# Moving the one-time state-space setup of a decoder block from VectorE to GpSimd, and splitting its second half over three feed-forward iterations

## The chip, the cores and the metric

The kernel runs on all 8 cores of one Trainium2 chip. Each core takes one of the 8 batch rows and runs the same program; no data goes between the cores. The metric is device time in microseconds (us) of the slowest core. Each core has TensorE (PE, matmuls), VectorE (DVE), ScalarE (ACT), GpSimd (POOL) and SyncE (SP, here only a DMA queue). DMAs are issued by SP, by POOL and, after the change, by ACT too; an engine that issues a DMA does so in its own program order, between its other instructions.

## The reference

One decoder layer, per core on a sequence of 2048 tokens and 1024 channels:

```python
x = layer_norm(ALPHA*x + 0.5*swiglu(x, ffn1_w_in, ffn1_w_out), ln1)
x = layer_norm(ALPHA*x + token_mixer(x, ...), ln2)      # gated convolution || S5 state space
x = layer_norm(ALPHA*x + 0.5*swiglu(x, ffn2_w_in, ffn2_w_out), ln3)
e = (p @ ple_w_in) * sigmoid(x @ ple_w_gate)
x = layer_norm(ALPHA*x + e, ln4)

def s5_scan(u, lam_re, lam_im, log_step, b, c, d_skip):  # 32 groups, 64 states each
    dt = exp(log_step); lam_bar = exp(lam*dt)
    b_bar = ((lam_bar - 1)/lam) * b
    states[t] = lam_bar*states[t-1] + b_bar @ u[t]
    y = real(c @ states) + d_skip*u
```

Only `s5_scan`'s parameters matter for the change: from `lam`, `log_step`, `b`, `c` and `d_skip` the kernel makes, once, the constant matrices with which it later computes the scan in blocks.

## The kernel before

A core works through its sequence in two halves (`m` = 0, 1) of 1024 tokens. In each half come: transposes of x on PE (8 tiles, evacuated from PSUM alternately by ACT and DVE), the first feed-forward block (`ffn`), the mixer, the second `ffn`, and the gated embedding.

`ffn` has two stages. Stage 1 is a loop of 11 iterations `j`; each takes 256 gate and 256 up columns of the weights, and does 4 steps (`fl`, `th`) of 16 matmuls. A step fills two PSUM banks (`ba`, `bb`, out of a ring of four, `nextA`), ACT takes Silu of the first (L675), DVE multiplies with the second into `H` (L676). PE can thus run two steps ahead of ACT and DVE, no more. The weights of iteration j+3 are loaded by two DMAs on POOL's queue (`load_w`, L645) at the end of iteration j, into one of three slots. Stage 2 multiplies `H` with `WOUT` (loaded by `load_wout`, four DMAs on POOL) and does a layer norm per 128 tokens.

The S5 setup is done once, in the first `ffn` of the first half. `s5_prologue_math` is run in a recording mode: at the program's start its eager DMAs are issued on SP, after the eight loads of x: first six small ones into buffer `bSM` (L452: lam, log_step), then 80 into `bPRO` (L466: 4 of b, 64 of c, 8 of d, 4 of the convolution's), nearly all of 4-byte pieces. All other instructions are put in a list (`deferred_q`, 235 of them), and `run_deferred(DEFER_RATE)` emits ten after each step of stage 1. The list is: 4 activations on ACT (Exp, Sin); some 208 operations on [128, 16] tiles, one after the other on DVE, up to L536; 6 on [128, 256] (L542 to L547), the first that read `bPRO`; 12 on [128, 2048] (L562 to L573); one copy on ACT (`QB`, L575); 4 DMAs on SP (`QT`, L578). A buffer is waited for as a whole, whichever part of it is read, and every engine, a DMA queue too, runs strictly in its program order.

When iteration `HOOK_J` = 6 ends, the rest of the list is emitted and the hook, `s5_prologue_pe`, follows: 32 transposes on PE with 16 evacuations on ACT into `PT` (L586 to L598); 6 DVE operations on [128, 2048] (L604 to L609), two ACT copies `PPB` (L611), 4 DMAs on SP to `PPS` (L616); then eight times 4 matmuls, one DVE multiply and 4 DVE operations into `TOEP` (L620 to L632). Then `load_wout` and `load_gb` are emitted, since their memory was in use by the setup.

Of the kernel before, what the change touches and what calls it, by code (L numbers as in the profile page):

```python
# [10 lines left out]
BF16 = mybir.dt.bfloat16  # L11
# [157 lines left out]
def build_program():  # L169
# [171 lines left out]
    def tt(en, out, a, b, op, reads, writes, mark=True):  # L341
        kb.op(en, lambda e: e.tensor_tensor(out, a, b, op), reads, writes, mark)  # L342
# [97 lines left out]
        return SM[:, i, :]  # L440

    def s5_prologue_math():
        e = "dve"
        (LR, LI, LS, DT, AA, TH, MAG, ZR, ZI, T1, T2, T3, T4,
         AR, DEN, WR, WI, NR, NI, IR, II) = [T(i) for i in range(21)]
        pairs = []
        for par in range(2):
# [1 line left out]
            pairs += [(LR[sl, :], lre_d[par:32:2, :].rearrange("g n -> n g")),  # L449
                      (LI[sl, :], lim_d[par:32:2, :].rearrange("g n -> n g")),  # L450
                      (LS[sl, :], lst_d[0, par:32:2].partition_broadcast(64))]
        kb.dma("sp", pairs, writes=[bSM], slow=True, eager=True)  # L452
        pairs = []
        for par in range(2):
            sl = slice(par * 64, (par + 1) * 64)
# [43 lines left out]
        tt(e, T1, LR, LR, ALU.mult, R, W, mark=False)  # L499
        tt(e, T2, LI, LI, ALU.mult, R, W, mark=False)  # L500
        tt(e, DEN, T1, T2, ALU.add, R, W, mark=False)
        kb.op(e, lambda en: en.reciprocal(DEN, DEN), reads=R, writes=W, mark=False)
        tt(e, T1, AR, LR, ALU.mult, R, W, mark=False)
        tt(e, T2, ZI, LI, ALU.mult, R, W, mark=False)
        tt(e, T1, T1, T2, ALU.add, R, W, mark=False)
# [6 lines left out]
        tt(e, T1, L8r, L8r, ALU.mult, R, W, mark=False)  # L512
        tt(e, T2, L8i, L8i, ALU.mult, R, W, mark=False)
        tt(e, T1, T1, T2, ALU.add, R, W, mark=False)
        kb.op(e, lambda en: en.reciprocal(T1, T1), reads=R, writes=W, mark=False)
        tt(e, IR, L8r, T1, ALU.mult, R, W, mark=False)
        stt(II, L8i, -1.0, T1, ALU.mult, ALU.mult, R, W, mark=False)
        copy_op(e, A1[:, :, 0], L8r, R, W, mark=False)
        copy_op(e, A1[:, :, 1], L8r, R, W, mark=False)
        ts(e, A2[:, :, 0], L8i, -1.0, None, ALU.mult, None, R, W, mark=False)  # L520
# [49 lines left out]
        tt(e, QNr, QNr, TA4, ALU.subtract, R3_, W3_, mark=False)  # L570
        tt(e, QNi, pw_b(PWF, 1), bc_b(Cre), ALU.mult, R3_, W3_, mark=False)
        tt(e, TA4, pw_b(PWF, 0), bc_b(Cim), ALU.mult, R3_, W3_, mark=False)
        stt(QNi, QNi, -1.0, TA4, ALU.mult, ALU.subtract, R3_, W3_, mark=True)  # L573
        QB = view(OFF["S5C"], BF16, [16, 2, 128])
        copy_op("act", QB, QN, R3_, W3_)  # L575
        for par in range(2):
# [1 line left out]
                kb.dma("sp", [(QT[ri * 64:(ri + 1) * 64, par:32:2, :], QB[par * 64:(par + 1) * 64, :, ri, :])],  # L578
                       reads=[bPRO], writes=[bS5C])

    def s5_prologue_pe():
        e = "dve"
        R3_, W3_ = [bSM, bPRO, bS5C], [bPRO, bS5C]
        IR, II = T(19), T(20)
        parts = int(os.environ.get("KDBG_HOOKPARTS", "7"))
        for bk in range(8 if parts & 1 else 0):  # L586
            b = nextA()
            for gpl in range(2):
                gp = 2 * bk + gpl
                for ri in range(2):  # L590
                    c0 = (gpl * 2 + ri) * 128
                    kb.op("pe", lambda en: en.transpose(PS[b][:, c0:c0 + 128], PN[:, gp, ri, :], IDF),
                          reads=[bPRO, bMISC], writes=[bPS[b]], mark=(gpl == 1 and ri == 1))
            for gpl in range(2):
                gp = 2 * bk + gpl
                copy_op("act", PT[:, 2 * gp:2 * gp + 2, :, :],
                        PS[b][:, gpl * 256:(gpl + 1) * 256].rearrange("p (ri par n) -> p par ri n", ri=2, par=2),
                        [bPS[b]], [bS5C])  # L598
        if not parts & 2:
            return  # L600
        irb = IR.unsqueeze(2).broadcast_to([128, 16, 128])
        iib = II.unsqueeze(2).broadcast_to([128, 16, 128])
        Pr, Pi = PN[:, :, 0, :], PN[:, :, 1, :]
        tt(e, TA, Pr, irb, ALU.mult, R3_, W3_, mark=False)  # L604
        tt(e, TB, Pi, iib, ALU.mult, R3_, W3_, mark=False)
        tt(e, TA, TA, TB, ALU.subtract, R3_, W3_, mark=False)
        tt(e, TB, Pi, irb, ALU.mult, R3_, W3_, mark=False)
        tt(e, Pr, Pr, iib, ALU.mult, R3_, W3_, mark=False)
        tt(e, Pi, TB, Pr, ALU.add, R3_, W3_, mark=True)  # L609
        PPB = view(OFF["R2"] + 16 * KBY, BF16, [16, 2, 128])  # L610
        copy_op("act", PPB[:, :, 0, :], TA, R3_, W3_)  # L611
        copy_op("act", PPB[:, :, 1, :], Pi, R3_, W3_)
        PPS = view(OFF["R2"] + 32 * KBY, BF16, [32, 128])
        for par in range(2):
            for ri in range(2):
                kb.dma("sp", [(PPS[ri * 64:(ri + 1) * 64, par:32:2, :], PPB[par * 64:(par + 1) * 64, :, ri, :])],  # L616
                       reads=[bS5C], writes=[bPRO])
        if not parts & 4:
            return
        for bk in range(8):  # L620
            b = nextA()
            for gl in range(4):
                g = 4 * bk + gl
                gp, par = g // 2, g % 2
                sl = slice(par * 64, (par + 1) * 64)
                o = PS[b][:, gl * 128:(gl + 1) * 128]
                mm(o, PPS[:, g, :], QT[:, g, :], True, True, [bPRO, bS5C], [bPS[b]], gl == 3)
            tt(e, TMASK, PS[b][:], MASK4, ALU.mult, [bPS[b], bMISC], [bPRO], mark=False)
            for gl in range(4):
                g = 4 * bk + gl  # L630
                stt(TOEP[:, g, :], IDF, DSK[:, g:g + 1], TMASK[:, gl * 128:(gl + 1) * 128],
                    ALU.mult, ALU.add, [bPRO, bMISC], [bS5C], mark=(gl == 3))  # L632

    def ffn(wi_d, wo_d, ln_idx, hook=None):
        if hook is None:
            load_gb(ln_idx)
        wo_v = wo_d.rearrange("(kt p) n -> p kt n", p=128)
        wi_v = wi_d.rearrange("(kt p) c -> p kt c", p=128)
        slots = {}

        def load_w(j):
            sl = next_slot()
            slots[j] = sl
            wsv = WS[sl].rearrange("p (k c) -> p k c", k=8)
            kb.dma("pool", [(wsv[:, :, 0:256], wi_v[:, :, 256 * j:256 * j + 256]),  # L645
                            (wsv[:, :, 256:512], wi_v[:, :, DFF + 256 * j:DFF + 256 * j + 256])],
                   writes=[bWS[sl]])

        for j in range(3):
            load_w(j)  # L650
        def load_wout():
            kb.handoff(r2_users, bWOUT)
            for ci, (a, b_) in enumerate(WCH):
                kb.dma("pool", [(WOUT[:, a:b_, :], wo_v[:, a:b_, :])], writes=[bWOUT[ci]])

        if hook is None:
            load_wout()
        kb.handoff(r1_users, [bH[f][th] for f in range(NF) for th in range(2)])
        for j in range(11):
            sl = slots[j]  # L660
            wsv = WS[sl].rearrange("p (k c) -> p k c", k=8)
            for fl in range(2):
                f = 2 * j + fl
                for th in range(2):
                    ba, bb = nextA(), nextA()
                    xr = [bXT[4 * th + i] for i in range(4)]
                    for k in range(8):
                        mm(PS[ba][:], wsv[:, k, fl * 128:(fl + 1) * 128], XT[:, k, th * 512:(th + 1) * 512],
                           k == 0, k == 7, [bWS[sl]] + xr, [bPS[ba]], k == 7)
                    for k in range(8):  # L670
                        mm(PS[bb][:], wsv[:, k, 256 + fl * 128:256 + (fl + 1) * 128],
                           XT[:, k, th * 512:(th + 1) * 512],
                           k == 0, k == 7, [bWS[sl]] + xr, [bPS[bb]], k == 7)
                    ti = next_tmp()
                    act(TMPA[ti], PS[ba][:], AF.Silu, [bPS[ba]], [bTMPA[ti]])  # L675
                    tt("dve", H[:, f, th * 512:(th + 1) * 512], TMPA[ti], PS[bb][:], ALU.mult,  # L676
                       [bTMPA[ti], bPS[bb]], [bH[f][th]])
                    if hook is not None:
                        kb.run_deferred(DEFER_RATE)
            if j + 3 < 11:  # L680
                load_w(j + 3)
            if hook is not None and j == HOOK_J:
                kb.run_deferred(100000)
                hook()
                load_wout()
                kb.handoff([bPRO], [bGB])
                load_gb(ln_idx)
        hs = [bH[f][th] for f in range(NF) for th in range(2)]
        for s in range(8):
            banks = [nextB(), nextB()]  # L690
            for hf in range(2):
                for k in range(NF):
                    mm(PS[banks[hf]][:], H[:, k, s * 128:(s + 1) * 128], WOUT[:, k, hf * 512:(hf + 1) * 512],
                       k == 0, k == NF - 1, [bH[k][s // 4], bWOUT[chunk_of(k)]], [bPS[banks[hf]]],
                       k == NF - 1)
            ln(s, [(PS[banks[0]][:], bPS[banks[0]]), (PS[banks[1]][:], bPS[banks[1]])], 2 * ALPHA, EPS4)
            if s > 0:
                transposes_tile(s - 1)
        transposes_tile(7)
        return hs + bWOUT  # L700
# [301 lines left out]
    s5_prologue_math()  # L1002
    kb.defer = False
    n_def = len(kb.deferred_q)
    HOOK_J = 6
    DEFER_RATE = (n_def + 4 * (HOOK_J + 1) - 1) // (4 * (HOOK_J + 1)) + 1
    if STAGE == -2:
        kb.run_deferred(100000)
    if STAGE == -2:
# [68 lines left out]
```

## Time and profile before

| | us |
|---|---|
| the runs shown | 2344.96, 2470.59, 2473.34 (median 2470.59) |
| the profiled execution, its own time | 2338.6 |
| its span, slowest core (core 3) | 2337.5 |
| span of the other cores | 2299.2 to 2336.6 |

All times of rows below are microseconds from the span's start on core 3. The span and the execution's own time differ by 1.1 us. The profiled execution stands 0.3% under the lowest of the runs and 5.3% under their median.

### The profile page before, as it was taken

The numbers are of one execution on the slowest core, as the hardware profiler recorded it, in microseconds if no ns is written. First come the engines' busy times: TensorE is split into PE (matmuls) and PEld (weight loads), VectorE is DVE, ScalarE is ACT, GpSimd is POOL, SyncE is SP. The second block draws the span as 40 slices with busy tenths as digits, with TensorE's granted clock in tenths as the row PEclk, the third lists the DMA queues.
The fourth block names the chain that finished last, engine by engine and source line by source line (L and its number), as shares of the span: only waits on it lengthen the run. The fifth ranks groups of instructions, "written<-read, shape, count | busy, mean of one in ns | idle before, by whom it ended". The sixth has DMA issues, their size and how long they took to land.

```text
span 2337.5 us, 22183 instructions; the slowest of 8 cores (2299.2 to 2337.5 us)
## 1 busy us (share of the span) xinstructions
PE 1551.3 (66%) x7200; PEld 737.4 (32%) x7200; DVE 847.7 (36%) x1806; ACT 448.7 (19%) x649; POOL 473.6 (20%) x338
## 2 busy tenths in 40 slices
PE   4933189783079648999443899967029847999562
PEld 2411034331044323444212344423014323444320
DVE  1615423315724521124243122424744541123244
ACT  1201111111032211111142111111023221111133
POOL 1100002410012440114233010422003151003323
PEclk7976589886589969999676999978569978999776
DMA  8982080192045079600426951074007019620301
GB/s 129 67 50 36 18 135 1 28 121 25 0 49 49 1 97 139 80 1 1 94 78 127 153 72 19 1 113 53 9 18 71 9 22 171 88 37 1 81 27 45
DMA packets 288177, 135.18 MB, mean 58 GB/s; under 512 B 161344, under 2 KB 267840, under 8 KB 287808
## 3 DMA queue, kind: packets, MB, share of 16 engines
q0 software_dynamic: 180928, 101.72, 33.9%
q1 hardware_dynamic: 107136, 32.04, 7.2%
q8 instruction: 60, 0.98, 0.2%
q14 instruction: 53, 0.43, 0.1%
HBM read 222.87 MB, written 8.39 MB: 99 GB/s over the span
## 4 chain that ended last, share of the span: by engine, by line
PE 42%; DVE 18%; DMA 14%; ACT 7%; SPq 7%; issue 6%; POOL 4%; DVEq 1%; ACTq 0%; POOLq 0%
PE ps L332 41%; DVE arena L342 9%; DMA arena<-ffn_w_in 8%; SPq L141 7%; DVE arena L351 5%; ACT arena L360 4%; POOL arena L342 4%; DMA arena<-arena 2%; DVE arena L412 2%; ACT L360 2%; DMA arena<-ple_w_in 2%; ACT arena L337 1%; DMA arena<-mix_w_in 1%; DVEq L80 1%; PE ps L396 1%
## 5 line engine op out<-in xcount | busy, mean ns | idle before, releaser
L332 PE MATMUL ps<-arena 128*128 128x512 bf16 (+2 forms) x6496 | 1444.7, 387 | 552.5 <-DMA arena<-arena 221.9
L332 PEld LDWEIGHTS ps<-arena 128*128 128x128 bf16 (+1 forms) x6496 | 642.8, 102 | 1340.4 <-issue 662.5
L342 POOL TENSOR_TENSOR arena<-arena 128x1024 f32<-128x1024 f32 x128 | 300.2, 2345 | 735.5 <-ACT arena L360 726.1
L342 DVE TENSOR_TENSOR arena<-arena 128x16 f32<-128x16 f32 (+8 forms) x696 | 280.5, 403 | 162.4 <-DMA arena<-conv_b 43.7
L360 ACT ACTIVATE arena<-ps 128x512 f32<-128x512 f32 (+1 forms) x320 | 189.1, 597 | 701.7 <-PE ps L332 685.2
L342 DVE TENSOR_TENSOR arena<-arena,ps 128x512 bf16<-128x512 f32 x176 | 120.9, 687 | 513.9 <-PE ps L332 481.8
L396 PE MATMUL ps<-arena 128*128 128x128 f32 x512 | 89.3, 335 | 163.8 <-POOL arena L342 115.2
L342 DVE TENSOR_TENSOR arena<-ps,arena 128x512 f32<-128x512 f32 (+1 forms) x136 | 89.7, 687 | 291.8 <-PE ps L332 135.0
L143 POOL DMA_DIRECT2D arena<-ffn_w_in x88 | 77.6, 892 | 577.2 <-PE ps L332 471.5
L360 ACT ACTIVATE arena<-arena 128x1024 f32<-128x1024 f32 (+2 forms) x140 | 109.1, 779 | 378.8 <-DVE arena L351 349.5
L143 POOL DMA_DIRECT2D arena<-mix_w_in x44 | 38.9, 892 | 468.2 <-PE ps L332 413.9
L396 PEld LDWEIGHTS ps<-arena 128*128 128x128 f32 x512 | 73.8, 174 | 185.3 <-issue 184.1
L337 ACT ACTIVATE arena<-ps 128x512 bf16<-128x512 f32 (+3 forms) x136 | 78.3, 578 | 239.9 <-PE ps L332 104.7
L360 ACT ACT_TABLE_LOAD x47 | 60.3, 1283 | 315.2 <-DVE arena L351 192.6
L351 DVE SCALAR_TENSOR_TENSOR arena<-arena 128x1 f32<-128x1 f32 (+3 forms) x226 | 102.4, 453 | 33.1 <-ACT arena L360 12.0
L339 DVE CAST arena<-ps 128x512 bf16<-128x512 f32 x76 | 52.4, 691 | 171.0 <-ACT arena L337 91.9
L351 DVE SCALAR_TENSOR_TENSOR arena<-arena,ps 128x512 f32<-128x512 f32 x96 | 65.7, 684 | 125.3 <-PE ps L332 120.4
L412 DVE BATCH_NORM_STATS2 arena<-arena 128x6 f32<-128x512 f32 x128 | 88.8, 694 | 14.3 <-DVE arena L351 1.4
L337 ACT ACTIVATE arena<-arena 128x4096 bf16<-128x4096 f32 (+1 forms) x5 | 14.7, 2934 | 238.4 <-DVE arena L339 151.5
L339 DVE COPY arena<-ps 128x512 f32<-128x512 f32 (+1 forms) x12 | 8.3, 691 | 75.4 <-ACT arena L337 54.9
L422 DVE RECIPROCAL arena<-arena 128x1 f32<-128x1 f32 x64 | 10.5, 164 | 59.5 <-ACT arena L360 59.5
L143 POOL DMA_DIRECT2D arena<-ffn_w_out x16 | 13.6, 880 | 76.6 <-DVE arena L351 76.6
(35 smaller groups left out, 130.0 us busy)
## 6 DMA issues: line engine op xcount, KB each, us to landing
arena<-ffn_w_in POOLq DMA_DIRECT2D x88, 512.0 KB, 12.0
arena<-ffn_w_out POOLq DMA_DIRECT2D x8, 1536.0 KB, 28.4
arena<-ffn_w_out POOLq DMA_DIRECT2D x8, 1280.0 KB, 41.6
arena<-x SPq DMA_DIRECT2D x16, 512.0 KB, 5.7
arena<-mix_w_in POOLq DMA_DIRECT2D x32, 256.0 KB, 5.2
out<-arena SPq DMA_DIRECT2D x16, 512.0 KB, 2.6
arena<-arena SPq DMA_DIRECT2D x16, 256.0 KB, 3.2
arena<-ln_g SPq DMA_DIRECT2D x8, 512.0 KB, 5.7
```

The lines of the kernel that those rows point to most:

```text
L80: E.h.wait_ge(sem, val)
L141: Q.h.dma_start(out=o, in_=i, allow_slow_non_contiguous=True).then_inc(ds.h, 16)
L143: Q.h.dma_start(out=o, in_=i).then_inc(ds.h, 16)
L332: kb.op("pe", lambda e: e.matmul(out, lhsT=lhsT, rhs=rhs, start=start, stop=stop), reads, writes, mark)
L337: kb.op("act", lambda e: e.activation(out=out, in_=in_, func=AF.Copy), reads, writes, mark)
L339: kb.op(en, lambda e: e.tensor_copy(out, in_), reads, writes, mark)
L342: kb.op(en, lambda e: e.tensor_tensor(out, a, b, op), reads, writes, mark)
L351: kb.op("dve", lambda e: e.scalar_tensor_tensor(out=out, in0=in0, scalar=scalar, in1=in1, op0=op0, op1=op1), reads, writes, mark)
L360: kb.op("act", lambda e: e.activation(out=out, in_=in_, func=func, **kw), reads, writes, mark)
L396: kb.op("pe", lambda e: e.transpose(PS[b][:, kk * 128:(kk + 1) * 128], X[:, s, k * 128:(k + 1) * 128], IDF), reads=[bX[s], bMISC], writes= ...
L412: kb.op("dve", lambda e: e.bn_stats(STATS[:, sl, hf, :], xs), reads=[bX[s]], writes=[bST[sl]], mark=False)
L422: kb.op("dve", lambda e: e.reciprocal(SDS[sl], SDS[sl]), reads=[bST[sl]], writes=[bST[sl]], mark=False)
```

## The change

The operations of `s5_prologue_math` and the six big ones of the hook go from DVE to POOL (`e = "pool"`). The two reciprocals stay on DVE. The two scalar_tensor_tensor operations become a tensor_scalar and a tensor_tensor each, so the list has 237 entries. The six `bSM` DMAs go from SP's to ACT's queue. The list is emitted from iteration 1 on, 13 a step, and `HOOK_J` is 5: the transposes, the six big operations, the `PPB` copies and the `PPS` DMAs (`hook(1)`) come after iteration 5, and the `TOEP` part (`hook(2)`, on DVE as before), `load_wout` and `load_gb` after iteration 7.

```diff
     def s5_prologue_math():
-        e = "dve"
+        e = "pool"
...
-        kb.dma("sp", pairs, writes=[bSM], slow=True, eager=True)
+        kb.dma("act", pairs, writes=[bSM], slow=True, eager=True)
...
-        kb.op(e, lambda en: en.reciprocal(DEN, DEN), reads=R, writes=W, mark=False)
+        kb.op("dve", lambda en: en.reciprocal(DEN, DEN), reads=R, writes=W)
...
-        kb.op(e, lambda en: en.reciprocal(T1, T1), reads=R, writes=W, mark=False)
+        kb.op("dve", lambda en: en.reciprocal(T1, T1), reads=R, writes=W)
         tt(e, IR, L8r, T1, ALU.mult, R, W, mark=False)
-        stt(II, L8i, -1.0, T1, ALU.mult, ALU.mult, R, W, mark=False)
+        ts(e, II, L8i, -1.0, None, ALU.mult, None, R, W)
+        tt(e, II, II, T1, ALU.mult, R, W)
...
-        stt(QNi, QNi, -1.0, TA4, ALU.mult, ALU.subtract, R3_, W3_, mark=True)
+        ts(e, QNi, QNi, -1.0, None, ALU.mult, None, R3_, W3_)
+        tt(e, QNi, QNi, TA4, ALU.subtract, R3_, W3_)
...
-    def s5_prologue_pe():
-        e = "dve"
+    def s5_prologue_pe(which=3):
+        e = "pool"
...
+        if which & 1:
+            hook_a_math()
+        if not which & 2:
+            return
+        hook_b()
+
+    def hook_a_math():
+        e = "pool"
...
+            tt(e, TA, Pr, irb, ALU.mult, R3_, W3_, mark=False)
+            tt(e, TB, Pi, iib, ALU.mult, R3_, W3_, mark=False)
+            tt(e, TA, TA, TB, ALU.subtract, R3_, W3_, mark=False)
+            tt(e, TB, Pi, irb, ALU.mult, R3_, W3_, mark=False)
+            tt(e, Pr, Pr, iib, ALU.mult, R3_, W3_, mark=False)
+            tt(e, Pi, TB, Pr, ALU.add, R3_, W3_, mark=True)
...
-                    if hook is not None:
+                    if hook is not None and j >= 1:
                         kb.run_deferred(DEFER_RATE)
             if j + 3 < 11:
                 load_w(j + 3)
             if hook is not None and j == HOOK_J:
                 kb.run_deferred(100000)
-                hook()
+                hook(1)
+            if hook is not None and j == HOOK_J + 2:
+                hook(2)
                 load_wout()
...
-    HOOK_J = 6
-    DEFER_RATE = (n_def + 4 * (HOOK_J + 1) - 1) // (4 * (HOOK_J + 1)) + 1
+    HOOK_J = 5
+    DEFER_RATE = (n_def + 4 * HOOK_J - 1) // (4 * HOOK_J) + 1
```

## Rows read from the trace of the kernel before

**Rows 1.** The page's first line.
```profile
span 2337.5 us, 22183 instructions; the slowest of 8 cores (2299.2 to 2337.5 us)
```
**Rows 2.** Waits, 0 to 450 us: who waited for whom; total us, times, longest.
```profile
PE ps L332 <- DVE arena L342: 64.3, 2, 45.9
...
PE ps L332 <- DMA arena<-arena: 34.0, 1, 34.0
...
PE ps L332 <- ACT arena L360: 21.9, 1, 21.9
```
**Rows 3.** Timeline of SP's queue, 0 to 180 us: start, us of issuing, transfer.
```profile
5.19 1.45 SPq L141 DMA_DIRECT2D arena<-ssm_lam_re  x1
...
39.73 4.55 SPq L141 DMA_DIRECT2D arena<-ssm_b_re  x1
```
**Rows 4.** Timeline of all engines, 0 to 120 us (idle before, releaser).
```profile
21.21 0.60 ACT L337 ACTIVATE arena<-ps 128x512 bf16<-128x512 f32 x1 [1.92 <-PE ps L396]
...
26.28 12.85 PE L332 MATMUL ps<-arena 128*128 128x512 bf16 x48 [4.31 <-DMA arena<-ffn_w_in]
...
55.94 1.28 ACT L360 ACT_TABLE_LOAD   x1 [25.39 <-DMA arena<-ssm_log_step]
...
61.00 59.19 PE L332 MATMUL ps<-arena 128*128 128x512 bf16 x264 [21.86 <-ACT arena L360]
```
**Rows 5.** Timeline of POOL, 60 to 180 us: the last weight load.
```profile
136.28 1.75 POOL L143 DMA_DIRECT2D arena<-ffn_w_in  x2 [12.07 <-PE ps L332]
```
**Rows 6.** Windows: the stretch's busy us by engine; last clock, DMA share, GB/s.
```profile
100.00:137.00 37.00, 37.00 (x173) 16.77 (x172) 22.35 (x102) 6.24 (x11) 4.22 (x5) 1.00 1.05 88
```
**Rows 7.** Timeline, 130 to 200 us: SP's queue with no weights in flight.
```profile
148.97 0.66 SPq L141 DMA_DIRECT2D arena<-ssm_c_im  x1
...
163.45 2.15 SPq L141 DMA_DIRECT2D arena<-ssm_c_im  x1
```
**Rows 8.** Timeline, 172 to 300 us: the big operations and the hook.
```profile
174.73 7.86 DVE L342 TENSOR_TENSOR arena<-arena 128x256 f32<-128x256 f32 x8 [43.66 <-DMA arena<-conv_b]
...
207.04 3.62 ACT L337 ACTIVATE arena<-arena 128x4096 bf16<-128x4096 f32 x1 [72.24 <-DVE arena L351]
...
230.78 7.52 ACT L337 ACTIVATE arena<-ps 128x256 bf16<-128x256 f32 x16 [13.04 <-DMA arena<-arena]
...
238.55 14.27 DVE L342 TENSOR_TENSOR arena<-arena 128x2048 f32<-128x2048 f32 x6 [19.09 <-ACT arena L337]
252.91 3.91 ACT L337 ACTIVATE arena<-arena 128x2048 bf16<-128x2048 f32 x2 [14.60 <-DVE arena L342]
269.74 0.58 PE L332 MATMUL ps<-arena 128*128 128x128 bf16 x4 [34.01 <-DMA arena<-arena]
...
293.76 6.41 PE L332 MATMUL ps<-arena 128*128 128x128 bf16 x24 [2.83 <-DVE arena L351]
...
297.58 2.51 POOL L143 DMA_DIRECT2D arena<-ffn_w_out  x3 [76.63 <-DVE arena L351]
```
**Rows 9.** Groups by form, POOL, 0 to 450 us: busy us, mean ns, idle before.
```profile
L342 POOL TENSOR_TENSOR arena<-arena 128x1024 f32<-128x1024 f32 x14 | 32.9, 2348 | 102.8 <-ACT arena L360 101.7
...
L372 POOL TENSOR_SCALAR_AFFINE_SELECT arena<-arena 128x512 f32<-128x512 f32 x1 | 0.8, 847 | 0.1
L369 POOL TENSOR_SCALAR_AFFINE_SELECT arena<-arena 128x128 f32<-128x128 f32 x1 | 0.3, 292 | 2.1 <-DVE arena L368 2.1
```
**Rows 10.** The chain that ended last, 0 to 500 us: start, us, what.
```profile
344.85 25.26 PE ps L332 x108
...
377.07 2.36 POOL arena L342
379.57 2.35 POOL arena L342
...
406.25 9.51 PE ps L332 x44
```
**Rows 11.** The tile ffn_w_out, 0 to 400 us: issue to landing of its four DMAs.
```profile
DMA to landing us min/median/max: 17.2/28.8/39.2
```

More of the change, by code:

```diff
@@ L585, in s5_prologue_pe @@
         parts = int(os.environ.get("KDBG_HOOKPARTS", "7"))
-        for bk in range(8 if parts & 1 else 0):
+        for bk in range(8 if (parts & 1 and which & 1) else 0):
             b = nextA()
@@ L600, in s5_prologue_pe @@
             return
[L601 to L609, printed above, removed]
@@ L610, in s5_prologue_pe @@
-        PPB = view(OFF["R2"] + 16 * KBY, BF16, [16, 2, 128])
-        copy_op("act", PPB[:, :, 0, :], TA, R3_, W3_)
-        copy_op("act", PPB[:, :, 1, :], Pi, R3_, W3_)
-        PPS = view(OFF["R2"] + 32 * KBY, BF16, [32, 128])
[L614 to L619, printed above, removed]
+        PPS = view(OFF["R2"] + 32 * KBY, BF16, [32, 128])
@@ new lines, in s5_prologue_pe @@
+        PPB = view(OFF["R2"] + 16 * KBY, BF16, [16, 2, 128])
+        if which & 1:
[5 more added lines that the diff above has]
+        e = "pool"
+        R3_, W3_ = [bSM, bPRO, bS5C], [bPRO, bS5C]
+        IR, II = T(19), T(20)
+        PPS = view(OFF["R2"] + 32 * KBY, BF16, [32, 128])
+        if True:
+            irb = IR.unsqueeze(2).broadcast_to([128, 16, 128])
+            iib = II.unsqueeze(2).broadcast_to([128, 16, 128])
+            Pr, Pi = PN[:, :, 0, :], PN[:, :, 1, :]
+            tt(e, TA, Pr, irb, ALU.mult, R3_, W3_, mark=False)
[4 more added lines that the diff above has]
+            tt(e, Pi, TB, Pr, ALU.add, R3_, W3_, mark=True)
+            PPB = view(OFF["R2"] + 16 * KBY, BF16, [16, 2, 128])
+            copy_op("act", PPB[:, :, 0, :], TA, R3_, W3_)
+            copy_op("act", PPB[:, :, 1, :], Pi, R3_, W3_)
+            PPS = view(OFF["R2"] + 32 * KBY, BF16, [32, 128])
+            for par in range(2):
+                for ri in range(2):
+                    kb.dma("sp", [(PPS[ri * 64:(ri + 1) * 64, par:32:2, :], PPB[par * 64:(par + 1) * 64, :, ri, :])],
+                           reads=[bS5C], writes=[bPRO])
@@ L620, in s5_prologue_pe, with hook_b @@
+    def hook_b():
+        e = "dve"
+        R3_, W3_ = [bSM, bPRO, bS5C], [bPRO, bS5C]
+        PPS = view(OFF["R2"] + 32 * KBY, BF16, [32, 128])
         for bk in range(8):
```

## The prediction

> **What bounds the kernel now.** I read the stretch that the change touches, the first feed-forward block of the first half; all later stages run the same instructions. The waits come first. In the 450 us at the start PE stands for 21.9 us behind ACT, for 64.3 us behind DVE and for 34.0 us behind the hook's DMAs [rows 2]: the setup, not the matmuls, sets the time of this block.
>
> The timeline then shows what is behind each of them. SP's queue is busy with the six `bSM` DMAs from 5.19 to 39.73 [rows 3]; their last piece releases ACT's Exp only at 55.94, ACT stands in front of its Silus until then, and PE, which began at 26.28, resumes at 61.00 [rows 4]. Iterations 1 to 5 are clean, 13.8 us each (12.07 idle and 1.75 of issuing between two weight loads on POOL) [rows 5]; that puts the start of iteration 1 at 136.28 - 5 x 13.82 = 67.2. At 131 (174.73 - 43.66) DVE meets the first instruction that reads `bPRO` and stands for 43.66 us until the 80th DMA has landed at 174.7; PE runs dry at about 137. Then the big DVE operations go on to 207.0, `QB` takes ACT 3.6, the four `QT` DMAs end at 230.8, the `PT` copies at 238.6, the six big operations at 252.9, and the `TOEP` part keeps PE from 269.74 to 293.76 [rows 8]. Stage 2 begins at 370.1 - 9.5 = 360.6: the chain has 108 matmuls there, of which the last 44 belong to stage 2 (44 take 9.51) [rows 10]. So whatever moves 360.6 moves the end. By the same rows an iteration right after a stall takes 25.26 - 9.51 = 15.75, that is 1.9 more than a clean one.
>
> **The start.** ACT now issues the six DMAs before its first evacuation. They took SP 34.5 us [rows 3]; on ACT they begin at about 1 us, but share the engines with the loads of x and SP's own stream. From below ACT is free at 36, from above at 56 (five of SP's next issues, 4.55 for the first, in between); I take 42, nearer to the row. PE has two tiles transposed by then and waits; six more take about 10 (all eight were evacuated by 21.8 while x was still arriving [rows 4]), so the matmuls begin at 52 instead of 26.3. The 21.9 us stall in iteration 0 is gone, because the setup starts in iteration 1. Iteration 0 ends at 52 + 15.8 = 68, against 67.2: removed stall and new delay cancel.
>
> **When `bPRO` is complete.** SP starts its 80 DMAs at 5.19 rather than at 39.73. If issuing were the limit, they would land 34.5 earlier, at 140. But between 100 and 137 us, with weights and small pieces together, the DMA share is 1.05 [rows 6]: the engines are full, and the six DMAs are still in them, from another queue. Then the end stays, at up to 177. I take it to stay, with one correction: the weight load at 136.28 [rows 5] falls away, since POOL is stuck (below). Up to 148.97 SP issued six beside that load; without weights it issues 17 in 14.5 us, 0.9 each [rows 7], so 14 in the same 12.7 us. Eight at 0.9 are 7: 167. The Trainium skill says the same outright (DMA: Bandwidth & Descriptors, Issuing engines are not separate DMA queues): all issuers end on the same 16 engines, and several of them save only issuing time. No trace here shows a DMA on ACT's queue; by that rule 140 is out.
>
> **The small operations on POOL.** 207 of the first 213 entries are POOL's (4 are ACT's, 2 DVE's), each waiting for the one before. No 16-column operation of POOL is in the trace. From below: the two affine selects give (847 - 292)/384 = 1.45 ns a column and 0.10 us fixed [rows 9]; with 16 columns at 2.3 ns and the 0.14 between two POOL operations (377.07 + 2.36 to 379.57) [rows 10] that is 0.28, DVE's own pace. From above: 128 columns of two inputs, 0.10 + 0.28 + 0.14 = 0.52. I take 0.38, nearer to the affine select with its gap (0.43) than to the floor. They start when iteration 1's first step has been through ACT and the Exp and Sin: 68 + 3.5 + 4.4 = 76. So 76 + 207 x 0.38 + 4 x 1.76 for the weight loads between them = 162, with the ends 141 and 191. Queued behind them on POOL are just those loads (each two iterations early, so 20 to 25 us late does no harm) and, on DVE, the two reciprocals: DVE stands for POOL at the end of iteration 2 for some 14 us, PE loses about 9. That costs nothing, because PE runs into the wait below anyway.
>
> **From there to stage 2.** The first operation on `bPRO` starts at the later of 167 and 162. Then, with POOL's 2.35 us at 1024 columns [rows 9] as 4.70 at 2048 and 0.14 between:
> - six on 256 columns, 0.59 + 0.14 each, 4.4; twelve at 4.84, 58.1; the tensor_scalar, one input at 1.45 ns, 3.2: together 65.6, where DVE had 32. End 232.6.
> - `QB` on ACT 3.6: 236.2. It is emitted behind the second step of iteration 5, so ACT stands before it all the time, and PE stops at the end of iteration 5, as it stopped before behind DVE. The cover that a freed DVE should give is gone, because ACT is as necessary to a step.
> - The four `QT` DMAs, 210.7 to 230.8 before: 20.1, and the `PT` copies with their tail 7.8 [rows 8]: 264.1. The weights of iteration 8 are queued on POOL behind all this and go out at about 233, early enough.
> - The hook's six operations on POOL, 6 x 4.84 = 29.0, where DVE had 14.3; `PPB` 3.9 [rows 8]: 297.0. `PPB` again stands in ACT's queue ahead of iteration 6's Silus, so PE does two of that iteration's steps in these 29 us and no more.
> - The other half of iteration 6 and iteration 7: 6.9 + 13.8 + 1.9 = 22.6, under which the `PPS` DMAs (12.9 before, PE waiting) are hidden: 319.6.
> - The `TOEP` part holds PE for 24.6, as before: 344.2. Then iterations 8 to 10: 41.4 + 1.9 = 43.3: 387.5.
>
> `load_wout` goes out at about 347 (3.8 after the last `TOEP` matmul [rows 8]) and took at most 39.2 [rows 11]: 386.6, just in time; PE's wait for iteration 10's weights, 7.5 in the old run, goes, as these are now issued ahead of `WOUT`.
>
> Stage 2 then begins at 387.5 instead of 360.6, **26.9 us later**. Against the profiled execution's own 2338.6 that gives 2365.5. The shown median, 2470.6, is 5.3% above that execution, whose span [rows 1] agrees with the lowest run; the forecast is for an execution like the profiled one.
>
> What is uncertain about the 18 big operations is their broadcast operands, which POOL has nowhere in this trace; on DVE broadcast and plain ones cost the same (14.27/6 = 2.38 [rows 8]). From below one input's 1.45 ns a column would give 3.2 each, 30 us less in all; from above two inputs at 1.45 each, 6.1, 22 more. I keep the plain POOL row, which is of the same operation. The skill has 4497 ns for one tensor_tensor of 2048 columns (GPSIMD Engine Reference, Performance versus the Vector engine); by it the sum would be 4 us lower, an estimate.
>
> **The rivals.**
> 1. POOL's small operations decide (slower). From a pitch of 0.41 on, POOL's list ends after `bPRO`; each further 0.1 costs 21 us. At 0.52 the list ends at 191: stage 2 at 411, total 2390; at 0.6, 2406. For it: POOL's fixed cost with a semaphore between dependent operations is only bounded here. Against: the affine select of 128 columns takes 0.29. Chance 0.27.
> 2. The `bSM` DMAs on ACT free SP's stream, `bPRO` lands at 140, and POOL keeps DVE's pitch (no slowdown). The big operations start at 141, stage 2 at 361.5: 2339, no change. Against it the DMA share of 1.05. Chance 0.13.
> 3. ACT is held until the end of its stream, at 60 or more. Everything on POOL starts 18 later and its list ends at 180: total 2378. Chance 0.07.
> 4. POOL takes the big ones at 3.2 us, together with rival 2's early start: 2309, about 1% faster. Beyond 2% faster would need DVE's own 2.3. Chance 0.03.
>
> The forecast keeps 0.50. What a measurement of this kernel can tell from no change is about 2%, 47 us, so 2292 and 2385. Slower than 2385 are most of rival 1 (0.22), the forecast with the dear big operations (26.9 + 22; 0.07) and a little of rival 3 (0.02): 0.31. Faster than 2292: 0.03. The rest, 0.66, lies within. The range goes from rival 2's 2339, rounded down, to rival 1 with part of the dear operations, 2390 + 28: 2338 to 2418.
>
> **What would show it.** First `ffn` matmul near 52, ACT standing before its first evacuation until about 42. SP's last small DMA near 167. POOL: [128, 16] operations at 0.38 start to start, [128, 2048] at 4.8. ACT idle some 85 us before `QB`, released by POOL. Stage 2 near 387. DVE much less busy in the first 250 us, to no use. Wrong would be: `bPRO` well before 160, a pitch of 0.5 or more, PE running during POOL's big operations, or a wait for `WOUT` in stage 2.

## The result, and the profile after

| | us, median of 32 runs each |
|---|---|
| before | 2349.7 (lowest 2337.2) |
| after | 2361.5 (lowest 2349.5) |
| ratio, after to before | 1.006, 95% interval 1.0042 to 1.0077 |

The change makes the kernel slower by 0.6%, 14 us. The forecast was 26.9 us slower, 2366 with a range of 2338 to 2418. The ratio leaves out the executions in the chip's slower state; two of the three runs shown ahead of the prediction were such, which is why their median, 2470.6, lay 5% above the medians here.

The page of the changed kernel, its first line and the row of busy time (engine, us, share, instructions): DVE has lost 79 us of work, POOL has gained 128, and the span is longer than in [rows 1].

```profile
span 2357.8 us, 22193 instructions; the slowest of 8 cores (2306.1 to 2357.8 us)
...
PE 1538.4 (65%) x7200; PEld 733.4 (31%) x7200; DVE 768.8 (33%) x1576; ACT 449.0 (19%) x649; POOL 601.2 (26%) x570
```

The profiled core is another one than before, so the places in the block are compared by the medians over the eight cores, read from the two traces (us from the start of each core's span):

| | before | after | difference |
|---|---|---|---|
| first matmul of the feed-forward block | 26.4 | 49.9 | +23.5 |
| small operations end | 130.4 | 157.1 | |
| first operation on `bPRO` | 171.3 | 159.8 | -11.5 |
| `QB` starts | 203.7 | 219.0 | +15.3 |
| the hook's six operations start | 234.7 | 247.7 | +13.0 |
| `PPB` ends | 253.0 | 275.8 | +22.8 |
| first layer norm of stage 2 | 362.1 | 373.9 | +11.8 |

So 11.5 us are gained up to the first operation on `bPRO`, 26.8 lost on the big operations of the list, 2.3 gained up to the hook, 9.8 lost on its six operations, 11.0 gained behind them: +11.8.

That this equals the difference of the two medians in the first table is in part chance. At the end of the span the medians over the cores of these two executions are 2316.8 and 2338.3, 21.5 apart, so 9.7 come from behind the first layer norm, where both kernels run the same instructions. That stretch took 1956 to 1972 in the thirteen profiled executions of this document, in no order of the kernels (before 1956.0, after 1965.7, the changed kernel once more 1966.6). The 0.6% rests on the timed runs, the 11.8 on the block.

On the profiled cores the block shows it as follows.

ACT's timeline at the start (start, us, what, idle before): six issues fill ACT from 1 to 44 us, and its first evacuation comes at 45 (before: at 7.5 and, the last, at 21.21 [rows 4]).

```profile
1.06 0.74 ACTq L141 DMA_DIRECT2D arena<-ssm_lam_re  x1
...
26.93 17.16 ACTq L141 DMA_DIRECT2D arena<-ssm_log_step  x1
44.17 1.28 ACT L337 ACT_TABLE_LOAD   x1 [44.17 <-issue]
45.47 1.09 ACT L337 ACTIVATE arena<-ps 128x512 bf16<-128x512 f32 x2
```

The timeline of all engines up to 130 us. Matmuls start at 53.65 and no longer stop in iteration 0 (before: [rows 4]); iteration 0 ends at 68.17, where POOL loads the next weights. POOL's list starts at 74.93. The first reciprocal keeps DVE waiting for POOL for 14.63 us, PE for 7.80.

```profile
53.65 50.24 PE L332 MATMUL ps<-arena 128*128 128x512 bf16 x232
...
68.17 1.76 POOL L143 DMA_DIRECT2D arena<-ffn_w_in  x2 [58.67 <-PE ps L332]
...
74.93 2.03 POOL L342 TENSOR_TENSOR arena<-arena 128x16 f32<-128x16 f32 x6 [2.44 <-ACT arena L360]
...
110.68 0.25 DVE L502 RECIPROCAL arena<-arena 128x16 f32<-128x16 f32 x1 [14.63 <-POOL arena L342]
...
111.68 5.42 PE L332 MATMUL ps<-arena 128*128 128x512 bf16 x16 [7.80 <-DVE arena L342]
```

The same view from 130 us on. 52 small operations in 19.65 us are 0.378 each. The big ones run from 160.85 to 219.98, and ACT has then stood 80.30 us before `QB`; the 16 `PT` copies end at 250, POOL's six take 24.12 (DVE: 14.27 [rows 8]), and ACT stands before `PPB` for another 24.49.

```profile
137.16 19.65 POOL L342 TENSOR_TENSOR arena<-arena 128x16 f32<-128x16 f32 x52
...
160.85 48.97 POOL L342 TENSOR_TENSOR arena<-arena 128x256 f32<-128x256 f32 x17 [0.21 <-POOL arena L339]
209.98 5.36 POOL L346 TENSOR_SCALAR arena<-arena 128x2048 f32<-128x2048 f32 x1 [0.16 <-POOL arena L342]
215.49 4.49 POOL L342 TENSOR_TENSOR arena<-arena 128x2048 f32<-128x2048 f32 x1
219.93 1.84 POOL L143 DMA_DIRECT2D arena<-ffn_w_in  x2
220.08 3.62 ACT L337 ACTIVATE arena<-arena 128x4096 bf16<-128x4096 f32 x1 [80.30 <-POOL arena L342]
...
242.66 7.54 ACT L337 ACTIVATE arena<-ps 128x256 bf16<-128x256 f32 x16 [17.99 <-DMA arena<-arena]
...
247.48 7.54 PE L332 MATMUL ps<-arena 128*128 128x512 bf16 x32
250.47 24.12 POOL L342 TENSOR_TENSOR arena<-arena 128x2048 f32<-128x2048 f32 x6 [28.70 <-ACT arena L337]
274.69 3.91 ACT L337 ACTIVATE arena<-arena 128x2048 bf16<-128x2048 f32 x2 [24.49 <-POOL arena L342]
```

PE's two steps of iteration 6 are the 32 matmuls at 247.48; the other two steps and iteration 7 follow from 279.23. PE's own timeline then has `TOEP` and, in one piece from 325.60, iterations 8 to 10 and stage 2 without a wait for weights:

```profile
279.23 22.76 PE L332 MATMUL ps<-arena 128*128 128x512 bf16 x100 [24.20 <-ACT arena L360]
305.14 0.38 PE L332 MATMUL ps<-arena 128*128 128x128 bf16 x4 [3.15 <-DVE arena L351]
...
325.60 63.16 PE L332 MATMUL ps<-arena 128*128 128x128 bf16 x284 [2.84 <-DVE arena L351]
```

The waits (0 to 450 us; total, times, longest) have changed hands. In [rows 2] PE stood for DVE; now ACT stands for POOL, and PE for ACT:

```profile
ACT arena L337 <- POOL arena L342: 104.8, 2, 80.3
...
PE ps L594 <- ACT arena L360: 76.7, 1, 76.7
```

### The profile page after: what moved, and what is told of

Read it like the earlier page. It is cut to its first block, busy times and chain, and to the rows that moved or that the text cites. A ratio compares the mean times of both kernels' runs of the same rounds, so it can differ in the third digit from the quotient of the medians.

```text
span 2357.8 us, 22193 instructions; the slowest of 8 cores (2306.1 to 2357.8 us)
## 1 busy us (share of the span) xinstructions
PE 1538.4 (65%) x7200; PEld 733.4 (31%) x7200; DVE 768.8 (33%) x1576; ACT 449.0 (19%) x649; POOL 601.2 (26%) x570
## 4 chain that ended last, share of the span: by engine, by line
PE 44%; DVE 16%; DMA 12%; POOL 10%; ACT 7%; issue 7%; ACTq 2%; DVEq 1%; POOLq 0%; SPq 0%
PE ps L332 43%; POOL arena L342 9%; DVE arena L342 7%; DMA arena<-ffn_w_in 7%; DVE arena L351 5%; ACT arena L360 4%; DVE arena L412 2%; ACT L360 2%; DMA arena<-ple_w_in 2%; DMA arena<-arena 2%; ACTq L141 2%; DMA arena<-mix_w_in 1%; ACT arena L337 1%; PE ps L396 1%; DVEq L80 1%
## 5 line engine op out<-in xcount | busy, mean ns | idle before, releaser
L342 POOL TENSOR_TENSOR arena<-arena 128x16 f32<-128x16 f32 (+3 forms) x324 | 414.4, 1279 | 786.8 <-ACT arena L360 718.3
L342 DVE TENSOR_TENSOR arena<-arena 128x1 f32<-128x1 f32 (+8 forms) x502 | 207.6, 414 | 53.9 <-DVE arena L342 2.1
L396 PE MATMUL ps<-arena 128*128 128x128 f32 x512 | 85.7, 327 | 196.7 <-POOL arena L342 117.4
L594 PE MATMUL ps<-arena 128*128 128x128 f32 x32 | 7.6, 425 | 92.4 <-ACT arena L360 76.7
```

Of the source, the lines that this page charges most:

```text
L396: kb.op("pe", lambda e: e.transpose(PS[b][:, kk * 128:(kk + 1) * 128], X[:, s, k * 128:(k + 1) * 128], IDF), reads=[bX[s], bMISC], writes= ...
```

## The experiments

The theory behind the prediction: stage 2 starts when the chain from the first operation on `bPRO` (the later of the 80 DMAs and the small list) through the big operations, `QB`, `QT`, `PT`, the six, `PPB` and `TOEP` is done, and each operation of that chain counts at the pace of its engine. The rivals: the engine of the big operations does not matter; the small list on POOL alone is the limit; ACT's issuing at the start goes to the end. The table has the medians over the cores in each profiled execution (us), and the ratio of the timed runs to those of the kernel before on the same chip. e1 to e4 ran on one chip, e5 to e7 on a second, e8 to e11 on a third; the kernel before has one profile only, that of the first row, so a difference in us to it can hold a difference of chips or of executions too.

| | first matmul | small list ends | `bPRO` landed | `QB` starts | first layer norm | ratio to before, interval |
|---|---|---|---|---|---|---|
| before | 26.4 | 130.4 | 171.2 | 203.7 | 362.1 | 1 |
| after | 49.9 | 157.1 | 158.0 | 219.0 | 373.9 | 1.006, 1.0042 to 1.0077 |
| e9_after_again | 46.9 | 153.9 | 166.5 | 225.9 | 381.8 | 1.0061, 1.0034 to 1.0088 |
| e1_big_on_dve | 47.6 | 154.5 | 168.4 | 202.2 | 342.5 | 0.9898, 0.9839 to 0.9957 |
| e2_small_on_dve | 48.1 | 136.8 | 166.9 | 226.7 | 380.7 | 1.0063, 1.0033 to 1.0094 |
| e3_bsm_on_sp | 27.5 | 150.8 | 172.7 | 232.1 | 385.6 | 1.0073, 1.0051 to 1.0095 |
| e4_no_split | 46.6 | 153.7 | 167.6 | 226.9 | 410.0 | 1.0201, 1.0145 to 1.0258 |
| e5_before_light_c | 27.5 | 132.1 | 78.9 | 164.6 | 329.5 | 0.979, 0.9755 to 0.9825 |
| e6_after_light_c | 47.2 | 154.4 | 76.7 | 213.8 | 368.5 | none |
| e7_own_buffers | 46.9 | 154.1 | 165.4 | 199.1 | 322.6 | 0.9806, 0.9762 to 0.9851 |
| e8_before_own_buffers | 27.4 | 131.6 | 179.3 | 211.7 | 349.6 | 0.9931, 0.9899 to 0.9962 |
| e10_c_by_pe | 27.4 | 132.0 | 70.2 | 164.5 | 306.8 | 0.9725, 0.9672 to 0.9778 |
| e11_c_by_pe_split | 27.4 | 148.7 | 85.7 | 181.2 | 289.5 | 0.9645, 0.9611 to 0.9679 |

**Big operations back on DVE.**

```diff
+        e = "dve"                       # from the six operations on 256 columns on
         R2_, W2_ = [bSM, bPRO], [bPRO]
...
     def hook_a_math():
-        e = "pool"
+        e = "dve"
```

> The changed kernel with its 25 big setup operations (the six on 256 columns, the thirteen on 2048 of the first part, the six of the hook) back on DVE; the small ones stay on POOL. Theory (the pace of the big operations sets stage 2's start): from the end of POOL's list (about 160) the first nineteen take 34 us instead of the 59 measured on POOL, the hook's six 14.3 instead of 24.1, so stage 2 starts about 35 us earlier than in the changed kernel (near 335 to 340) and the kernel is some 20 us faster than before, ratio 0.990 to 0.993. Rival (ACT and PE are held by something else there, the engine of the big operations does not matter): no difference to the changed kernel, ratio 1.006.

DVE's timeline of this run: nineteen operations from 172.68 to 206.24, six in 14.27.

```profile
172.68 7.87 DVE L342 TENSOR_TENSOR arena<-arena 128x256 f32<-128x256 f32 x8 [34.69 <-DMA arena<-conv_b]
...
181.06 21.45 DVE L342 TENSOR_TENSOR arena<-arena 128x2048 f32<-128x2048 f32 x9
202.61 1.23 DVE L346 TENSOR_SCALAR arena<-arena 128x2048 f32<-128x2048 f32 x1
203.95 2.29 DVE L342 TENSOR_TENSOR arena<-arena 128x2048 f32<-128x2048 f32 x1
...
230.51 14.27 DVE L342 TENSOR_TENSOR arena<-arena 128x2048 f32<-128x2048 f32 x6 [18.62 <-ACT arena L337]
```

Against e4_no_split, which has the changed kernel's start and ran on the same chip, `QB` starts 24.7 us earlier with `bPRO` landed within 1 us; against the changed kernel the ratio falls from 1.006 to 0.990, as the theory has it. The rival that the engine does not matter is out: this is where the change loses. What is left of the change is then a gain of about 1%.

**Small operations back on DVE.**

```diff
     def s5_prologue_math():
-        e = "pool"
+        e = "dve"
...
+        e = "pool"                      # from the six operations on 256 columns on
         R2_, W2_ = [bSM, bPRO], [bPRO]
```

> The changed kernel with the 207 small setup operations back on DVE, the big ones on POOL. In the changed kernel bPRO landed at 158.7 and POOL's small list ended at 160.7, so both ends nearly meet. Theory (the small pieces' stream is right behind POOL's list): the first big operation starts when bPRO lands, 155 to 166, and stage 2's start moves by -5 to +5 us. Rival (POOL's small list alone was the limit): DVE ends its list near 125 and stage 2 starts 20 to 30 us earlier, ratio 0.995 or less.

The list ends 17 us earlier than in e4_no_split (136.8 against 153.7), and `QB` starts at 226.7, where that run had 226.9: nothing. Both wait for `bPRO`, at 167. The small list on POOL costs nothing, because it is hidden under the stream of small pieces, and it gains nothing either.

**The six DMAs back on SP.**

```diff
-        kb.dma("act", pairs, writes=[bSM], slow=True, eager=True)
+        kb.dma("sp", pairs, writes=[bSM], slow=True, eager=True)
```

> The changed kernel with the six bSM DMAs back on SP's queue. Both theories: ACT is free at once and the first matmul of the feed-forward block is at 26 instead of 53.6; PE stands in iteration 1 for the Exp until about 56. Theory (the same pieces pass through the same 16 DMA engines, so bPRO lands no earlier): POOL's list ends near 146, but bPRO lands at 160 to 167 and stage 2 moves by 0 to +7 us. Rival (ACT's 44 us of issuing go straight to the end): POOL's list starts 15 us earlier and stage 2 with it, ratio 1.000.

ACT's and POOL's timelines: Exp waits for the last of the six, as before, and POOL, done with its list at 149, waits 27.47 us for the last of the 80.

```profile
58.41 1.28 ACT L360 ACT_TABLE_LOAD   x1 [12.54 <-DMA arena<-ssm_log_step]
```

```profile
148.73 0.20 POOL L339 COPY arena<-arena 128x16 f32<-128x16 f32 x1
176.40 48.97 POOL L342 TENSOR_TENSOR arena<-arena 128x256 f32<-128x256 f32 x17 [27.47 <-DMA arena<-conv_b]
```

The first matmul comes 19 us earlier and `bPRO` 5 us later than in e4_no_split (167 to 168 in e1, e2 and e4, all on this chip); `QB` follows `bPRO`. ACT's 44 us at the start cost nothing at the end.

**No split.**

```diff
-            if hook is not None and j == HOOK_J + 2:
+            if hook is not None and j == HOOK_J:
                 hook(2)
```

> The changed kernel with both halves of the hook after iteration 5 (and the loads of WOUT and of the layer norm's constants with them). Theory (the split hides the four PPS DMAs under half of iteration 6 and iteration 7): PE waits for them, 13 to 21 us, and loses the two steps of iteration 6 that it now does beside POOL's six operations, so stage 2 starts 15 to 25 us later, ratio 1.012 to 1.017. Rival (these DMAs are hidden anyway): no difference to the changed kernel, ratio 1.006.

The split is worth more than expected: 29 us by the first layer norm against e2_small_on_dve, on the same chip, and 28 against e9_after_again, on another; both start `QB` within about 1 us of this run. PE stands from the transposes until the `PPS` DMAs have landed, 43.8 us (POOL's six operations and `PPB` fall into them), and then a second time, for weights that are issued behind `WOUT` (issued at 324.59): I had counted only the first. Waits and timeline:

```profile
PE ps L332 <- DMA arena<-arena: 43.8, 1, 43.8
```

```profile
324.59 3.44 POOL L143 DMA_DIRECT2D arena<-ffn_w_out  x4 [45.03 <-DVE arena L351]
...
376.12 44.24 PE L332 MATMUL ps<-arena 128*128 128x512 bf16 x196 [11.39 <-DMA arena<-ffn_w_in]
```

**A lighter c, in both kernels.** Four DMAs of 64-byte pieces take the place of 64 of 4-byte pieces; c's values then lie in another order in `GBs` than the computation wants.

```diff
-            for gp in range(16):
-                pairs += [(GBs[sl, 2, gp, :], cre_d[2 * gp + par].rearrange("i n -> n i")),
-                          (GBs[sl, 3, gp, :], cim_d[2 * gp + par].rearrange("i n -> n i"))]
+            for ci, cd in ((2, cre_d), (3, cim_d)):
+                cv = cd.rearrange("g i (a b) -> g (i a) b", a=4)
+                pairs.append((GBs[sl, ci, :, :], cv[par:32:2].rearrange("g n j -> n g j")))
```

> The kernel before with the 64 DMAs of c (4-byte pieces) replaced by 4 of 64-byte pieces; the values of c land in a wrong order, so the scan's output is not the reference's, the instructions after it are the same. Theory: bPRO lands by about 75, DVE's wait of 43.7 us and PE's of 45.9 are gone, stage 2 starts 40 to 46 us earlier, ratio 0.980 to 0.983. Rival (DVE's own list or something else sets that time): less than 20 us, ratio over 0.991.

> The changed kernel with the same 4 DMAs for c (values in a wrong order). Theory (POOL's small list is by now as late as bPRO and hides it): POOL's list still ends at 150 to 160 and stage 2 starts 0 to 10 us earlier than in the changed kernel, ratio 1.002 to 1.006. Rival (the stream of small pieces is still the limit): 40 us earlier, ratio 0.990.

In the kernel before, `bPRO` lands at 79 and DVE goes from its list into the big operations without a wait, at 131.88 on the profiled core:

```profile
131.53 0.18 DVE L339 COPY arena<-arena 128x16 f32<-128x16 f32 x1
131.88 7.86 DVE L342 TENSOR_TENSOR arena<-arena 128x256 f32<-128x256 f32 x8 [0.17 <-DVE arena L339]
```

By the medians the big operations start 39 us earlier than before, the first layer norm 33 us, less than the 40 to 46 expected. The timed runs are 2.1% faster (interval 1.75 to 2.45), a little more than expected; why the 2.1%, 49 us, is more than the 33 of the block isn't shown, as there is no profile of the kernel before on this chip. In the changed kernel, `bPRO` lands at 77, but the big operations start at 154.6, when POOL's list ends; the first layer norm comes 5 to 13 us earlier than in the two profiled executions of the changed kernel. Its timed runs give no ratio, so the size of that gain stays open. The same stream of DMAs that holds up DVE's list for 41 us is nearly hidden by POOL's slower one.

**The changed kernel once more.**

> The changed kernel itself, once more, on one chip with the three kernels below. Its profiled execution had bPRO landed at 158 (median of the cores) and POOL's small list ended at 157, while four kernels with the same start and the same 80 DMAs had bPRO at 165 to 173. Theory (bPRO is as a rule the later of the two): the first operation on bPRO starts at 158 to 170, right when bPRO lands, in any case not before POOL's list ends at 154 to 158; stage 2's first layer norm at 372 to 384, ratio 1.004 to 1.010.

On this chip `bPRO` lands at 166.5, and POOL's timeline on the slowest core has its wait:

```profile
153.49 0.20 POOL L339 COPY arena<-arena 128x16 f32<-128x16 f32 x1
175.94 48.97 POOL L342 TENSOR_TENSOR arena<-arena 128x256 f32<-128x256 f32 x17 [22.25 <-DMA arena<-conv_b]
```

So `bPRO` is the later of the two on this chip, and level with the list in the first profile; between these two executions of one kernel its landing differs by 8.5 us. e8_before_own_buffers, which has the old start, had it at 179.3 on this same chip, 12.8 later: the 11.5 gained in the first pair of profiles comes again here.

**Buffers of their own.** Since the loss was in the chain after `bPRO`, the next runs shorten it. e7 is e1 with these buffers, e8 the kernel before with them. `QT` and `PPS` write their own tiles, but wait for one another and for the copies through `bS5C` and `bPRO`:

```diff
+    bQT = [Buf() for _ in range(4)]
+    bPPS = [Buf() for _ in range(4)]
-                       reads=[bPRO], writes=[bS5C])
+                       reads=[bPRO], writes=[bQT[2 * par + ri]])
-                           reads=[bS5C], writes=[bPRO])
+                           reads=[bS5C], writes=[bPPS[2 * par + ri]])
-                mm(o, PPS[:, g, :], QT[:, g, :], True, True, [bPRO, bS5C], [bPS[b]], gl == 3)
+                mm(o, PPS[:, g, :], QT[:, g, :], True, True, bPPS + bQT, [bPS[b]], gl == 3)
```

> As the changed kernel with the big operations on DVE, and the four QT and four PPS DMAs each with a buffer of its own instead of bS5C and bPRO, so that they go out back to back, the PT copies do not wait for them, and the TOEP matmuls do not wait for the DVE operations of the bank before. Theory: QT's 19 us shrink to some 5 beside the PT copies (8 us), so 14 to 19 us less; TOEP's 24 us shrink towards DVE's own 8 x 2.5 = 20, and PE goes on to iteration 8 while DVE finishes; stage 2 starts 50 to 60 us earlier than in the changed kernel, ratio 0.980 to 0.985. Rival (another wait takes their place, WOUT's landing first of all, since it goes out only when the setup ends): 35 us or less, ratio 0.990.

> The kernel before with nothing changed but the buffers: each of the four QT and four PPS DMAs has one of its own. Theory (half of the hook's time before is waits between its own parts): QT and PT together shrink from 27 us to about 10, PPS from 13 to 8, TOEP from 27 to 20, and PE goes on without waiting for TOEP; the first layer norm comes 25 to 32 us earlier than before, ratio 0.986 to 0.990. Rival (the change's split already hides these waits, so that they are worth little): under 10 us.

Timeline of e7_own_buffers: the `PT` copies follow `QB` at once, 206.41 after 204.54 (in the changed kernel they waited 17.99 for `QT`).

```profile
200.92 3.62 ACT L337 ACTIVATE arena<-arena 128x4096 bf16<-128x4096 f32 x1 [64.55 <-DVE arena L342]
...
204.63 32.05 SPq L143 DMA_DIRECT2D arena<-arena  x8
...
206.41 7.52 ACT L337 ACTIVATE arena<-ps 128x256 bf16<-128x256 f32 x16 [0.89 <-PE ps L597]
...
214.38 14.27 DVE L342 TENSOR_TENSOR arena<-arena 128x2048 f32<-128x2048 f32 x6 [7.90 <-ACT arena L337]
```

e7 came as expected. In the kernel before, the gain was 0.7%, half of what I expected: from the first operation on `bPRO` to the first layer norm 170 us instead of 191, of which `QT` with `PT` gives 11 where I had put 17.

**A version that beats both.** c loaded in 256-byte pieces and turned on PE, in the kernel before with those buffers; then with the list from iteration 2 on and the hook split over iterations 6 and 7.

```diff
+        pairs = [(CST[:, ci, :, dup, :], cd.rearrange("(t g) i n -> (g i) t n", t=4))
+                 for ci, cd in ((0, cre_d), (1, cim_d)) for dup in range(2)]
+        kb.dma("sp", pairs, writes=[bCS], slow=True, eager=True)
...
+                kb.op("pe", lambda en: en.transpose(PS[b][:, t * 128:(t + 1) * 128],
+                                                    CST[:, ci, t, :, :].rearrange("p d n -> p (d n)"), IDF),
...
+                copy_op("act", GBs[sl, 2 + ci, :, :],
+                        PS[b][sl, :].rearrange("p (g q i) -> p g q i", q=2, i=16)[:, :, par, :],
...
-                    if hook is not None:                        # the second version only
+                    if hook is not None and j >= 2:
...
-                hook()
+                hook(1)
+            if hook is not None and j == HOOK_J + 1:
+                hook(2)
```

> The kernel before with those buffers, and c loaded in 4 DMAs of 256-byte pieces and turned by 8 transposes on PE with 4 evacuations on ACT, in place of 64 DMAs of 4-byte pieces. Theory: the 64 DMAs cost the 33 us that the wrong-order load gained and the two gains add; the first layer norm comes 55 to 65 us earlier than before, ratio 0.972 to 0.976. Rival (WOUT's load, which starts when the setup ends, or iteration 10's weights become the limit): 40 us or less.

> The same with two ideas of the change, but all setup operations on DVE: the list is emitted from iteration 2 on (13 a step), so that PE does not stand for the Exp in iteration 0, and the TOEP part comes one iteration after the first half of the hook. Theory: PE's stall of 22 us in iteration 0 goes and the split hides PPS; the first layer norm 15 to 30 us earlier than with the kernel just named, ratio 0.960 to 0.970. Rival (WOUT lands too late when the setup ends nearer to stage 2): no gain over it.

Both came as expected: 2.8% and 3.6% faster than before (of the 2.8, e8 has 0.7 with the buffers alone). The second keeps the change's two ideas on the schedule, and all arithmetic on DVE.

## Why the prediction was right in its direction and too large in its size

The working, term by term, against the medians over the cores. "Forecast" is the difference to the kernel before that the prediction's sum contains; it was read on core 3, so the differences are compared and not the places.

| step | forecast | measured |
|---|---|---|
| first operation on `bPRO` | -7.7 (167 against 174.7) | -11.5 (e9 against e8: -12.7) |
| big operations of the list | +33.3 (65.6 against 32.3) | +26.8 |
| `QB` to the hook's six | 0 | -2.3 |
| the six, and `PPB` | +14.6 | +9.8 |
| from there to stage 2 | -13.3 | -11.0 |
| sum | +26.9 | +11.8 |

- **The mechanism** held at each step but one, the reason for `bPRO`'s landing (below): ACT free at 44 (forecast 42), matmuls from 53.65 (52), iteration 0's end at 68.17 (68), the pitch of small operations 0.378 (0.38), POOL's list and `bPRO` nearly level, ACT and PE standing still during POOL's big operations, PE two steps into iteration 6, `PPS` hidden. e1, e2 and e3 show by removal that of the three moves (big operations, small operations, six DMAs) only the first costs.
- **The step that failed is the price of POOL's big operations**, "twelve at 4.84, 58.1" in the list and "6 x 4.84 = 29.0" in the hook. It carries 11 of the 15 us by which the sum was too large: 6.5 in the list, which took 59.2 in all and not 65.6, and 4.8 in the hook, whose six took 24.1. The 18 are not of one kind. The by-form view of the changed kernel (mean ns) has 3925 for tensor_tensor on 2048 columns. One by one, the twelve with a broadcast input take 3.66 (both inputs, in the list) or 3.61 (one, in the hook), the six plain ones 4.49. On all cores of the six profiles with these operations on POOL it is 3.60 to 3.66 and 4.49 to 4.50. I had seen that broadcast and plain cost the same on DVE [rows 8] and carried that over; on POOL it does not hold. Here are the list's first and third operation on 2048 columns, the first broadcast, the third plain, and then the groups:

```profile
165.63 3.66 POOL L342 TENSOR_TENSOR arena<-arena 128x2048 f32<-128x2048 f32 x1
...
173.24 4.49 POOL L342 TENSOR_TENSOR arena<-arena 128x2048 f32<-128x2048 f32 x1
```

```profile
L342 POOL TENSOR_TENSOR arena<-arena 128x2048 f32<-128x2048 f32 x18 | 70.7, 3925 | 31.1 <-ACT arena L337 28.7
L346 POOL TENSOR_SCALAR arena<-arena 128x2048 f32<-128x2048 f32 x1 | 5.4, 5363 | 0.2 <-POOL arena L342 0.2
```

  Of the 18, twelve broadcast at 3.64 and six plain at 4.49 make 70.7; at the 4.70 of the prediction 84.6, which is 14 us more. Against that stands the tensor_scalar, which took 5.36 where the affine select's slope gave 3.2: 2 us dearer. All the broadcast ones are multiplications and all the plain ones additions or subtractions, so the operation could be the cause too; against it stand the plain pair of [rows 10], a multiplication of 2.36 and an addition of 2.35.
- The row of 1024 columns scaled up (2 x 2.35) was 5% too dear for the plain ones too. The Trainium skill (GPSIMD Engine Reference, Performance versus the Vector engine) has 4497 ns for a tensor_tensor add of 2048 columns: the trace agrees for the plain ones, 4.49.
- **`bPRO`** came 4 to 5 us earlier than forecast against the kernel before, and the reason given for its 7.7 is not confirmed. The load of 136.28 did not fall away: on the profiled core POOL issues at 68, 92, 114, 135 and 157 where the kernel before had six loads from 67 to 136. e3 loads at much the same pace (80, 102, 124 and 145), with the six DMAs back on SP, and has `bPRO` at 172.7, some 5 us later than the other three on its chip. So part of the gain seems to hang on the six DMAs' queue, which the forecast put at nothing; but the cores of one execution spread over 10 us, and the cause stays open. That `bPRO` did not come 34.5 earlier is shown by both profiles: rival 2 is out, as its early landing did not happen. The Trainium skill's rule that queues of several engines end on the same 16 DMA engines (DMA: Bandwidth & Descriptors, Issuing engines are not separate DMA queues) agrees with these landings, 158.0 and 166.5.
- **Luck.** That the forecast of 2365.5 us came within 4 of the measured 2361.5 is partly luck. It stood on the profiled execution's 2338.6, 11.1 under the median of the kernel before, and that offset 11.1 of the 15.1 by which the forecast difference was too large.
- Rival 1 (a dearer pitch) is out by the 0.378, rival 3 (ACT held to 60) by the 44. `WOUT` was as close as the sum had it: its four DMAs took up to 40.6 to land from 329.4 on, and PE did not wait.

## What to carry to other kernels

An instruction moved to a slower engine is free only if nobody waits for its result. Here ACT took DVE's place in front of the same data, because every step of the loop needs ACT as well as DVE, and in-order queues pass a wait on. Find the chain first (here small-piece DMAs, then twenty-five dependent operations, then DMAs that wait for one another through a shared buffer), and shorten it: own buffers and larger pieces gave 2.8%, a schedule with a later start and a split hook another 0.8%; the choice of engine for the big operations was worth 1.6%, from 1.006 to 0.990. A row of the same operation is not enough to price it on another engine: the operands' form (broadcast, scalar, plain) counts too.

## What the runs showed of the hardware

- POOL's tensor_tensor on [128, 2048] f32 took 3.66 with two broadcast inputs, 3.61 with one, 4.49 with two plain ones, and its one-input tensor_scalar 5.36; DVE took 2.29 for each of the first three and 1.23 for the last (e1).
- A dependent [128, 16] operation cost POOL 0.378 start to start, DVE 0.280 (2.80 for ten, in the kernel before), so POOL is 1.35 times slower there, where it is 1.6 to 4.4 times slower on the wide ones.
- The last of six DMAs of 4-byte pieces held ACT's queue for 17.16 us, and ACT's first evacuation came at 45.47 instead of 7.45: an engine that computes stands still while it issues. In this kernel the end did not pay for it (e3).
